# Group-norm products of an RWKV-7 scan on GpSimd instead of VectorE, with transposes and gating one chunk later

### Which function is being tuned?

```python
D_MODEL, SEQ, DEPTH, DEC_BATCH = 1024, 1024, 2, 8
HEAD_DIM, N_A_HEADS, A_WIDTH = 64, 8, 512

def rwkv7_mix(pa, shift_prev, S0, W, l):
    ...
    y, S = rwkv7_scan(rh, dh, kh, vh, -kk, kk * ah, S0.astype(F32))
    mean = jnp.mean(y, axis=-1, keepdims=True)
    var = jnp.mean(jnp.square(y - mean), axis=-1, keepdims=True)
    yn = ((y - mean) * lax.rsqrt(var + LNX_EPS)).reshape(Bn, T, A_WIDTH)
    yn = yn * W['lnx_g'][l].astype(F32) + W['lnx_b'][l].astype(F32)
    bonus = (jnp.sum(rh * kh * W['r_k'][l].astype(F32), axis=-1, keepdims=True) * vh).reshape(Bn, T, A_WIDTH)
    out = (yn + bonus) * g.astype(F32)
    return out.astype(pa.dtype), pa[:, -1], S

    ...
    mixed = jnp.concatenate([ya, yb.astype(ya.dtype)], axis=-1) @ W['w_out'][l]
    x = x + mixed
```

### What does the change do?

The three products of `y_norm` go to GpSimd for groups 0 to 5; VectorE keeps the reciprocal (`y_inverse`), and also the whole of `y_norm` for groups 6 and 7. The transposes and the gating of groups 0 to 5 stand in chunks 10 to 15 instead of 9 to 14. The tile with the roots gets a second buffer. On GpSimd the loads of kept attention values and the subtractions `out_low` of the first third of the tokens take their places between and behind the products.

```diff
@@ -305,7 +305,8 @@
         ctok = at("y_bonus", 64, EX + 4320)[:, :].rearrange("p (m g) -> p m g", m=8)
-        ymu, yss = at("y_mean", 8, EX + 4384), at("y_root", 8, EX + 4392)
+        ymu = at("y_mean", 8, EX + 4384)
+        yss = [at(f"y_root{q}", 8, (EX + 4392, EX + 4256)[q]) for q in range(2)]
 
@@ -320,6 +321,8 @@
         NORM_AT = {9: 0, 10: 1, 11: 2, 12: 3, 13: 4, 14: 5}
+        BACK_AT = {10: 0, 11: 1, 12: 2, 13: 3, 14: 4, 15: 5}
+        LOOP_NORMS = len(NORM_AT)
         OUT_BANKS = (0, 1, 3)
@@ -567,12 +570,37 @@
                 kept_low = d["att_keep"].rearrange("p (k t) -> p k t", k=4)
-                for c in range(NC3):
+
+                def y_norm(m):
+
+                    z = yn[m % 2]
+                    eng.wait_ge(vector_steps, e.at(f"y_rs{m}"))
+                    if m == 0:
+                        eng.wait_ge(lg_in, e.at("lg_in"))
+                        eng.wait_ge(vector_steps, e.at("T_out110"))
+                    if m > 1:
+                        eng.wait_ge(tensor_steps, e.at(f"yt{m - 2}"))
+                    eng.tensor_tensor(heads_of(z[:, :]), heads_of(yt[m % 5][:, :]), bcast(yss[m % 2][:, :], 2, HD), ALU.mult).then_inc(pool_steps, e.step(f"y_scaled{m}"))
+                    eng.wait_ge(pool_steps, e.at(f"y_scaled{m}"))
+                    eng.tensor_tensor(z[:, :], z[:, :], lgr[:, :], ALU.mult).then_inc(pool_steps, e.step(f"y_gain{m}"))
+                    eng.wait_ge(pool_steps, e.at(f"y_gain{m}"))
+                    eng.tensor_tensor(z[:, :], z[:, :], bv[m % 5][:, :], ALU.add).then_inc(pool_steps, e.step(f"y_n{m}"))
+
+                def low_back(c):
+
                     eng.wait_ge(tensor_steps, e.at(f"bkt{11 + 2 * c}"))
                     eng.dma_start(hl[:, 4:8, cs(c)], kept_low[:, :, cs(c)]).then_inc(att_back[c], e.load(f"att_back{c}", f"att_back{c}"))
-                    if c == 0:
-                        for o in range(4):
-                            out_low(c, o)
+
+                for m in range(3):
+                    y_norm(m)
+                low_back(0)
+                y_norm(3)
+                low_back(1)
+                y_norm(4)
+                y_norm(5)
+                for o in range(4):
+                    out_low(0, o)
+                low_back(2)
                 eng.sem_inc(pool_idle, 1)
@@ -850,13 +878,13 @@
                     eng.wait_ge(vector_steps, e.at(f"y_ss{m}"))
-                    a(yss[:, :], yss[:, :], ACT.Sqrt, bias=eps_lnx, scale=1.0 / HD).then_inc(scalar_steps, e.step(f"y_rt{m}"))
+                    a(yss[m % 2][:, :], yss[m % 2][:, :], ACT.Sqrt, bias=eps_lnx, scale=1.0 / HD).then_inc(scalar_steps, e.step(f"y_rt{m}"))
 
                 def out_high(c, o):
 
                     eng.copy(hh[:, o, cs(c)], proj[:, 4 + o, cs(c)]).then_inc(scalar_steps, e.step(f"out_high{c}{o}"))
 
-                a(yss[:, 0:1], eps_lnx, ACT.Sqrt).then_inc(scalar_steps, e.step("root_table"))
+                a(yss[0][:, 0:1], eps_lnx, ACT.Sqrt).then_inc(scalar_steps, e.step("root_table"))
                 eng.wait_ge(pool_steps, e.at("S_zero"))
@@ -893,7 +921,7 @@
                     if n in (10, 12, 14):
-                        eng.wait_ge(vector_steps, e.at(f"y_n{n // 2 - 5}"))
+                        eng.wait_ge(pool_steps, e.at(f"y_scaled{n // 2 - 5}"))
                     of_head = yt[n // 2 % 5][HEAD[n % 2], :].rearrange("p (k h i) -> p h k i", k=4, h=2)
@@ -1352,22 +1380,22 @@
                     eng.wait_ge(scalar_steps, e.at(f"y_sq{m}"))
-                    if m:
-                        eng.wait_ge(vector_steps, e.at(f"y_n{m - 1}"))
-                    eng.tensor_reduce(yss[:, :], heads_of(ysq[:, :]), AX.X, ALU.add).then_inc(vector_steps, e.step(f"y_ss{m}"))
+                    if m > 1:
+                        eng.wait_ge(pool_steps, e.at(f"y_scaled{m - 2}"))
+                    eng.tensor_reduce(yss[m % 2][:, :], heads_of(ysq[:, :]), AX.X, ALU.add).then_inc(vector_steps, e.step(f"y_ss{m}"))
+
+                def y_inverse(m):
+
+                    eng.wait_ge(scalar_steps, e.at(f"y_rt{m}"))
+                    eng.reciprocal(yss[m % 2][:, :], yss[m % 2][:, :]).then_inc(vector_steps, e.step(f"y_rs{m}"))
 
                 def y_norm(m):
 
                     z = yn[m % 2]
-                    eng.wait_ge(scalar_steps, e.at(f"y_rt{m}"))
-                    eng.reciprocal(yss[:, :], yss[:, :]).then_inc(vector_steps, e.step(f"y_rs{m}"))
-                    if m == 0:
-                        eng.wait_ge(lg_in, e.at("lg_in"))
-                        eng.wait_ge(vector_steps, e.at("T_out110"))
-                    if m > 1:
-                        eng.wait_ge(tensor_steps, e.at(f"yt{m - 2}"))
+                    y_inverse(m)
+                    eng.wait_ge(tensor_steps, e.at(f"yt{m - 2}"))
                     eng.wait_ge(vector_steps, e.at(f"y_rs{m}"))
-                    tt(heads_of(z[:, :]), heads_of(yt[m % 5][:, :]), bcast(yss[:, :], 2, HD), ALU.mult).then_inc(vector_steps, e.step(f"y_scaled{m}"))
+                    tt(heads_of(z[:, :]), heads_of(yt[m % 5][:, :]), bcast(yss[m % 2][:, :], 2, HD), ALU.mult).then_inc(vector_steps, e.step(f"y_scaled{m}"))
                     eng.wait_ge(vector_steps, e.at(f"y_scaled{m}"))
@@ -1387,7 +1415,7 @@
                     if m > 4:
-                        eng.wait_ge(vector_steps, e.at(f"y_n{m - 5}"))
+                        eng.wait_ge(pool_steps, e.at(f"y_n{m - 5}"))
                     tt(heads_of(bv[m % 5][:, :]), heads_of(bank[3][:, :]), bcast(ctok[:, m, :], 2, HD), ALU.mult).then_inc(vector_steps, e.step(f"y_bv{m}"))
@@ -1419,7 +1447,7 @@
                     if n in NORM_AT:
-                        y_norm(NORM_AT[n])
+                        y_inverse(NORM_AT[n])
                     if n in SQUARE_AT:
@@ -1438,8 +1466,8 @@
                         bonus_v((n + 1) // 2)
-                    if n in NORM_AT:
-                        y_gate(NORM_AT[n])
+                    if n in BACK_AT:
+                        y_gate(BACK_AT[n])
 
@@ -1975,8 +2003,8 @@
                         eng.wait_ge(scalar_steps, e.at(f"bk_ev{n - 1}"))
-                    if n - 2 in NORM_AT:
-                        eng.wait_ge(vector_steps, e.at(f"y_gated{NORM_AT[n - 2]}"))
+                    if n - 2 in BACK_AT:
+                        eng.wait_ge(vector_steps, e.at(f"y_gated{BACK_AT[n - 2]}"))
                     for o in range(4):
@@ -2050,7 +2078,10 @@
 
-                    eng.wait_ge(vector_steps, e.at(f"y_n{m}"))
+                    if m < LOOP_NORMS:
+                        eng.wait_ge(pool_steps, e.at(f"y_n{m}"))
+                    else:
+                        eng.wait_ge(vector_steps, e.at(f"y_n{m}"))
                     for o in range(4):
@@ -2114,9 +2145,12 @@
                     last.then_inc(tensor_steps, e.step(f"y{n}"))
-                    if n in NORM_AT:
-                        eng.wait_ge(scalar_steps, e.at(f"bk_ev{n + 1}"))
-                        tokens_back(NORM_AT[n])
+                    if n in BACK_AT:
+                        if more:
+                            eng.wait_ge(scalar_steps, e.at(f"bk_ev{n + 1}"))
+                        else:
+                            eng.wait_ge(vector_steps, e.at(f"y_gated{BACK_AT[n] - 1}"))
+                        tokens_back(BACK_AT[n])
                     if more:
```

### What did one profiled run look like?

One profiled execution on the slowest core, in us unless ns is written; L12 is line 12 of the kernel. 1 busy time (PEld: TensorE's weight loads), 2 busy tenths in 40 slices (PEclk: granted clock), 3 DMA queues, 4 the chain that ended last, 5 costly groups with the idle time before them and its releaser, 6 DMA issues.

```text
span 2845.2 us, 49543 instructions
## 1 busy us (share of the span) xinstructions
PE 2745.1 (96%) x20804; PEld 2600.1 (91%) x20804; DVE 1549.4 (54%) x2783; ACT 842.4 (30%) x1809; POOL 592.7 (21%) x291
## 2 busy tenths in 40 slices
PE   8999979899999999999999998898999999999998
PEld 7989758799999999999998896787999999999998
DVE  7684698866333333333477757988563333333334
ACT  4362345524111111111424624354331111111112
POOL 2111300223222222222221131003222222222223
PEclk9999969999999999999999997799999999999999
DMA  4102200322111111111230121013211111111111
GB/s 164 38 26 69 94 9 21 109 81 83 45 45 48 50 45 45 45 45 45 80 105 31 29 87 65 9 31 125 84 60 45 45 45 45 45 51 54 46 45 60
DMA packets 57739, 163.19 MB, mean 57 GB/s; under 512 B 9520, under 2 KB 24368, under 8 KB 56752
## 3 DMA queue, kind: packets, MB, share of 16 engines
q1 hardware_dynamic: 54064, 151.59, 16.6%
q0 software_dynamic: 3456, 8.45, 1.0%
HBM read 137.20 MB, written 21.77 MB: 56 GB/s over the span
## 4 chain that ended last, share of the span: by engine, by line
PE 80%; DVE 13%; ACT 4%; issue 2%; DMA 0%; SPq 0%; POOL 0%; DVEq 0%; ACTq 0%
PE bank L1711 23%; PE bank L1713 22%; PE bank L1712 22%; ACT a_scores L673 1%; DVE a_stats L1137 1%; DVE a_scores L1134 1%; PE bank L2115 1%; PE bank L1970 1%; PE bank L2035 1%; DVE act_low L1023 1%; DVE c_NT L1307 1%; DVE a_stats L1139 1%; PE bank L1733 1%; PE bank L2046 1%; PE bank L1787 1%
## 5 line engine op out<-in xcount | busy, mean ns | idle before, releaser
L1711 PE MATMUL bank<-act_high,w_high 128*128 128x344 f32 x3504 | 1142.1, 326 | 22.6 <-DVE act_low L1023 13.6
L1713 PE MATMUL bank<-act_high,w_low 128*128 128x344 f32 x3504 | 1121.9, 320 | 0.0
L1712 PE MATMUL bank<-act_low,w_high 128*128 128x344 f32 x3504 | 1120.9, 320 | 0.0
L509 POOL TENSOR_TENSOR w_low<-w_raw,w_high 128x1024 fp32r<-128x1024 f32 x200 | 493.3, 2473 | 1751.2 <-ACT w_high L609 1747.0
L1711 PEld LDWEIGHTS bank<-act_high,w_high 128*128 128x128 f32 x3504 | 661.6, 189 | 42.6 <-POOL w_low L509 17.2
L1712 PEld LDWEIGHTS bank<-act_low,w_high 128*128 128x128 f32 x3504 | 660.5, 188 | 5.0 <-issue 2.4
L1713 PEld LDWEIGHTS bank<-act_high,w_low 128*128 128x128 f32 x3504 | 661.1, 189 | 0.0
L1659 DVE TENSOR_TENSOR resid<-bank,resid 128x344 f32<-128x344 f32 x528 | 270.5, 516 | 210.4 <-PE bank L1713 210.4
L609 ACT CAST w_high<-w_raw 128x1024 fp32r<-128x1024 f32 x200 | 206.5, 1043 | 528.1 <-PE bank L1713 526.6
L1711 PE MATMUL bank<-f_mid_high,w_high 128*128 128x344 f32 x1056 | 340.8, 323 | 4.0 <-DVE resid L1659 4.0
L1713 PE MATMUL bank<-f_mid_high,w_low 128*128 128x344 f32 x1056 | 339.3, 321 | 0.0
(11 more groups left out here) (273 smaller groups left out, 2820.2 us busy)
## 6 DMA issues: line engine op xcount, KB each, us to landing
w_raw<-wts SPq DMA_DIRECT2D x200, 512.0 KB, 3.6
resid<-x SPq DMA_DIRECT2D x3, 1376.0 KB, 9.4
att_high_keep<-a_high_tmp SPq DMA_DIRECT2D x8, 516.0 KB, 2.7
att_keep<-proj SPq DMA_DIRECT2D x8, 516.0 KB, 2.6
act_high<-att_high_keep POOLq DMA_DIRECT2D x2, 2064.0 KB, 9.1
act_low<-att_keep POOLq DMA_DIRECT2D x6, 688.0 KB, 4.6
x_keep<-resid SPq DMA_DIRECT2D x3, 1376.0 KB, 6.2
o_y<-resid SPq DMA_DIRECT2D x2, 1376.0 KB, 5.7
```

The costliest lines, as they stand in the source:

```text
L509: eng.tensor_tensor(wl[s][:, :], raw[s][:, :], wh[s][:, :].bitcast(F32), ALU.subtract).then_inc(w_low, 1)
L1711: mm(out, wh[s][:, wcols], act_h, start=start, stop=False)
L1712: mm(out, wh[s][:, wcols], act_l, start=False, stop=False)
L1713: return mm(out, wl[s][:, wcols], act_h, start=False, stop=stop)
```

### How fast was the old version?

| | |
|---|---|
| time, median of 3 | 2845.28 us (2844.91 to 2847.25) |
| span of the profiled execution | 2845.2 us |
| TensorE busy (PE) | 2745.1 us, 96% |
| VectorE busy (DVE) | 1549.4 us, 54% |
| ScalarE busy (ACT) | 842.4 us, 30% |
| GpSimd busy (POOL) | 592.7 us, 21% |
| mean granted TensorE clock | 0.973 of full speed |
| GpSimd subtraction L509, 128x1024 | 2473 ns, mean of 200 |

### What happened to the run time?

About level: a run takes 0.26% more time than it did.

| | before | changed |
|---|---|---|
| time, median of 10 runs each | 2846.20 us (2844.91 to 2847.75) | 2853.32 us (2851.42 to 2856.50) |
| ratio to before | | 1.0026, 95% interval 1.0018 to 1.0034 |
| span of the profiled execution | 2845.2 us | 2849.6 us |
| VectorE busy | 1549.4 us | 1534.2 us |
| GpSimd busy | 592.7 us | 641.9 us |

The kernel is slower by 7.1 us.

A forecast was written before the change was run, and what follows sets the result against it. The prediction took TensorE to nearly bound the chunks and VectorE the end of the scan. A price of 3.8 less a gain of 1.8 made 2.0 us per layer, 4.0 for two: 2849.3 us, range 2845.0 to 2853.5.

The forecast's parts named there:

- Price at the end of the scan: After chunk 15, group 5's gating waits for TensorE ahead of group 6's norm: centring about 3.6 to 4.0 us later.
- Gain in the chunks: In the group-norm chunks, moved products and moved transposes together gain 1.8 us per layer.
- the 1.2 us: In six chunks, products taken off VectorE win 1.2 us per layer, of at most 2.44 us TensorE idle time.
- The 0.59 us: One group's transposes on TensorE, moved from chunk 9 to 15, leave the chunk loop ahead of chunk 15: 0.59 us.
- counter-case: Chunks gain only 0.8 us, slow clock stretches tail transposes, 4.3 lost: 3.5 us per layer, 2852.5 us; slower outcome 0.34.

The follow-up runs named there:

- the second trace: The changed kernel run once more, with nothing altered, for a second trace of it; measured 2854.07 us, ratio 1.0026 to the kernel before.

### Why was the prediction wrong?

The prediction had 4.0 us more, 2849.3 us, and held a time within 0.2% of before for likeliest; the kernel took 7.1 us more, 0.26% (interval 0.18% to 0.34%), at 2853.32 us just inside the range given. Of the distance between 2849.3 and 2853.32 us, 0.9 us is the start: the prediction added to 2845.28 us, the median of three runs, and ten runs give 2846.20 us.

**Main cause.** The change puts the gating of group 5 behind chunk 15, ahead of the norm of group 6 in VectorE's list, and VectorE then waits 2.45 us for TensorE with that norm undone. Undoing this one order (norm of group 6 first, gating of group 5 after it), with all products still on GpSimd, brought the kernel from 2854.07 to 2846.79 us, level with the 2847.04 us of the kernel before. Making the transposes and the gating one chunk later with all products on VectorE, as before, took 2856.78 us. So the slower end belongs to the later timing, not to GpSimd.

**Price at the end of the scan: right in mechanism, in size with some luck.** The prediction named this wait and priced it at 3.6 to 4.0 us per layer; the two traces of the changed kernel lose 3.6, 3.9, 2.1 and 5.0 us from chunk 15 to the sample-token products, 3.7 us in the mean. Its parts differ. The norm of group 6 took 4.47 us and not 2.44, since its last product was stretched to 2.72 us beside a GpSimd subtraction, and the centring behind it began 5.0 us later than before (559.61 us where it was 554.61). In return the sample-token products that follow took 3.35 us where they had taken 4.63. The prediction counted neither, and they nearly cancel. Making GpSimd start that subtraction after the norm moved the hold-up to the next product and won nothing (2855.67 us).

**Gain in the chunks: the step that failed.** The prediction counted 1.8 us per layer, 1.2 us of TensorE's 2.44 idle us plus 0.59 us for the transposes that leave chunk 9. The traces show 1.3 us in both layers, 0.92 of it in chunk 9 (8.45 to 7.53 us) and 0.30 in chunk 11 (8.42 to 8.12). The term that was too large is the 1.2 us: only TensorE's waits for VectorE's state step went, 0.44 us of idle time in the first layer (2.44 to 2.00), and the 2.0 us that remain are waits for ScalarE's copies, as before. The 0.59 us did come back, but not by themselves as the sum has it: with the transposes and the gating later and the products left on VectorE, chunk 9 of the second layer took 8.46 us, and TensorE waited 0.9 us for the state step in it where it had waited 0.3. With the products on GpSimd that wait is gone, and chunk 9, without transposes, is 0.59 us shorter than chunk 11, which has them (7.53 and 8.12 us). No run has the products on GpSimd and the transposes where they were, so the two shares were not measured apart (0.59 and 0.44 us make 1.0; the other 0.3 us was not placed). The gain was 0.5 us per layer too high, and with 1.3 us in its place the prediction's sum is 5.0 us for both layers and not 4.0.

**What the sum left out.** From chunk 8 to the last addition of the output projection the two traces of the changed kernel are longer by 4.9 and 5.9 us for both layers. In one layer of the second trace 1.4 us comes from TensorE, which did the sums ahead of the output projection partly at half clock, behind a wait of 3.2 us; the prediction had a slow clock only in its counter-case, for the transposes. About 1.7 us between these 5.4 us in the mean and the 7.1 us of the medians stay open. They lie outside the stretch that was changed, where the traces differ both ways: the first trace of the changed kernel is the fastest of its ten runs and 4.4 us longer than the one before over the whole span, the second is 10.5 us longer, 4.6 of them outside. The state step of chunk 8 of the first layer, ahead of all that was changed, falls between 494.0 and 497.0 us. The kernel with the norm first runs through these stretches too and shows no loss, and the measured interval reaches from 5.1 to 9.7 us.

The strongest counter-case of the prediction, slower at 2852.5 us, came nearest (its own sum, twice 3.5 us, gives 2852.3), but in part by luck: it has a gain of 0.8 us per layer from the transposes alone, which alone gained nothing, and a price of 4.3 us where 3.7 were measured.

### What carries over to other kernels?

When work is moved one round later in a loop, ask where the last round's share lands: here the later timing of all six groups won nothing alone and 1.3 us a layer together with the moved products, and the sixth group fell behind the loop, where an in-order engine with a full list had to wait for it. Put the work that is ready ahead of the work that waits; the order of two operations was worth 7 us, more than the move of 36 products to another engine. And when two engines both have little slack, work taken off one gains only as far as the other keeps up (0.59 us of transposes taken off TensorE gained nothing while VectorE kept its products); ask which list set the time of each round, and count of an engine's idle time only the waits for the engine that is relieved (0.44 of 2.44 us here).

### What did the runs show of the hardware?

VectorE products with both operands in SBUF did not run beside a GpSimd product; the one that started later waited for the other to finish. A 128x512 product of VectorE that began 0.50 us after a GpSimd subtraction took 2.72 us instead of 0.69 and ended at 559.69, 0.55 us after the subtraction (556.47 + 2.67 = 559.14). It went the other way too: the second of the new GpSimd products took 1.60 to 1.80 us instead of 1.27 where VectorE's centring product, begun before it, was still running. VectorE's state step of 128x256, which began while that GpSimd product ran, took 1.04 to 1.40 us in these chunks instead of 0.42. Reductions and products that read PSUM were not held: beside GpSimd's subtractions a 128x512 reduction took 0.68 us and the four gating products 1.11 us, and with GpSimd idle 0.69 and 1.12. The Trainium skill has the rule in "SBUF — State Buffer", section "Who interferes with whom": a VectorE instruction with two SBUF inputs contends with a GpSimd instruction that reads SBUF, over a pair of ports that is an exclusive lock, and the order of issue decides which of the two blocks. The trace agrees, by the numbers just given. In the chunks the hold-up of the state step cost nothing that the trace shows: from 498 to 545 us TensorE waited 0.4 us for the state step before the change and not at all after it. The three moved products took on GpSimd:

```profile
L583 POOL TENSOR_TENSOR y_normed<-y_tokens,y_root x12: 1032/1040/1044, 500.7 to 1947.4; 128x512 f32<-128x512 f32 x12
L585 POOL TENSOR_TENSOR y_normed<-y_normed,y_ln_gain x12: 1265/1768/1799, 501.8 to 1948.5; 128x512 f32<-128x512 f32 x12
L587 POOL TENSOR_TENSOR y_normed<-y_normed,y_bonus_v x12: 1328/1329/1333, 503.7 to 1950.2; 128x512 f32<-128x512 f32 x12
```

That is (least, median and longest, in ns) 1.5 to 2.6 times the 0.69 us on VectorE; the middle one takes 1265 and 1267 ns in the two chunks in which VectorE does no centring just ahead of it, although the state step runs beside it there too, and the longer times are the hold-up by the centring.
